# Hybrid decoder layer: masked level copies split by pairs of heads between VectorE and ScalarE, and an out gate moved to GpSimd

### What does this kernel compute?

```python
log_a = log_sigmoid(gate_lr @ w_gate_up + b_gate) / GLA_TAU
b = cumsum(log_a)                          # within a chunk
A[i, j] = sum(q[i] * k[j] * exp(b[i] - b[j])) for i >= j
o = A @ v + (q * exp(b)) @ state           # state: running sum of decayed k^T v
y_gla = rmsnorm(o) * silu(out_gate)
x = x + concat(y_swa, y_gla, y_mem) @ w_out
```

### What was edited?

Three plain rectangles (all of level 0, and the two blocks of level 1) are copied without a mask. The heads are taken as two pairs: VectorE copies the first pair's plain parts and then its five masked levels; ScalarE copies the plain parts of the second pair behind its copy of the first turn, and VectorE then takes the second pair's five masked levels. The second turn waits for the first pair alone. On TensorE the scores of the next block's second half now stand ahead of the turn of the keys, and on ScalarE the copy of the turned keys stands behind that of the second turn. The out gate, tanh(x) * x + x, was one pass of VectorE and is two passes of GpSimd for all blocks but the last.

```diff
+        PLAIN = ((0, HEAD, HEAD, 2 * HEAD, 0), (0, HEAD // 2, HEAD // 2, HEAD, 1),
+                 (HEAD, 3 * HEAD // 2, 3 * HEAD // 2, 2 * HEAD, 1))
+        MASKED_LEVELS = range(2, SPLITS)
+        TAKEN_FIRST = len(PLAIN) + len(MASKED_LEVELS)
+        TAKEN = TAKEN_FIRST + len(MASKED_LEVELS)
+
+        def plain_level(n, heads, piece):
+
+            row, row_end, col, col_end, l = piece
+            at = l * HEAD + (row if l else 0) // 2
+            return (A_T[n % 2][row:row_end, heads, col:col_end],
+                    ps[row:row_end, LEVEL_BANK + heads.start:LEVEL_BANK + heads.stop, at:at + col_end - col])
...
                 elif u == 1:
-                    pe.wait_ge(level_taken, SPLITS * (n + 1))
+                    pe.wait_ge(level_taken, TAKEN * n + TAKEN_FIRST)
...
                 if more:
+                    scores(pe, 1, n + 1)
                     turn_k_hat(n)
-                    scores(pe, 1, n + 1)
                 gla_out(n)
...
+            def copy_levels(n):
+                act.wait_ge(level_ready, n + 1)
+                act.wait_ge(diag_set, n + 1)
+                for piece in PLAIN:
+                    to, got = plain_level(n, slice(2, 4), piece)
+                    nc.scalar.activation(to, got, ACT.Copy).then_inc(level_copied, 1)
...
                 pt_copy(0, n)
+                copy_levels(n)
                 if more:
                     gate_decays(n + 1)
-                    k_hat_copy(n)
...
                 pt_copy(1, n)
+                if more:
+                    k_hat_copy(n)
...
-                for l in range(SPLITS):
...
-                    nc.vector.copy_predicated(to, mask, got).then_inc(level_taken, 1)
-                    if n == NB - 1 and l == 2:
+                for heads in (slice(0, 2), slice(2, 4)):
+                    if heads.start == 0:
+                        for piece in PLAIN:
+                            to, got = plain_level(n, heads, piece)
+                            nc.vector.tensor_copy(to, got).then_inc(level_taken, 1)
+                    else:
+                        dve.wait_ge(level_copied, levels_copied(n))
+                    for l in MASKED_LEVELS:
...
+                        nc.vector.copy_predicated(to, mask, got).then_inc(level_taken, 1)
+                    if n == NB - 1 and heads.start == 0:
                         mem_denominators(n)
...
-                    if n:
-                        gate_out(n - 1)
                     gate_edges(dve, n + 1)
...
+            def gate_out(n):
+                pool.wait_ge(out_gate_tanh, n + 1)
+                nc.gpsimd.tensor_tensor(tanh_of(n), tanh_of(n), ggT[:, :, blk(n)], ALU.mult).then_inc(pool_product, 1)
+                pool.wait_ge(pool_product, GLA_OUT + n + 2)
+                nc.gpsimd.tensor_tensor(ggT[:, :, blk(n)], ggT[:, :, blk(n)], tanh_of(n), ALU.add).then_inc(out_gate_ready, 1)
...
                     log_low(nc.gpsimd, n + 2)
+                if n:
+                    gate_out(n - 1)
```

More of the change, by code:

```diff
@@ L215, in build @@
         NCONST = len(consts)
+        level_copied = x_landed[7]
         h_hi_ready = sem("h_hi_ready")
@@ L1705, in build, with levels_copied @@
         SHIFTS = 6
+        PLAIN = ((0, HEAD, HEAD, 2 * HEAD, 0), (0, HEAD // 2, HEAD // 2, HEAD, 1),
[8 more added lines that the diff above has]
+                    ps[row:row_end, LEVEL_BANK + heads.start:LEVEL_BANK + heads.stop, at:at + col_end - col])
+        def levels_copied(n):
+            return 16 + len(PLAIN) * (n + 1)
         def unit_count(u, n):
@@ L1884, in turn_k_hat @@
                 pe.wait_ge(edge_ready, n + 1)
-                pe.wait_ge(level_taken, SPLITS * (n + 1))
+                pe.wait_ge(level_taken, TAKEN * (n + 1))
                 nc.tensor.transpose(ps[:, VALUE_BANK, 0:P], edges[:, n % 2, 1, :], ident[:, :]).then_inc(k_hat_turned, 1)
@@ L2101, in take_levels @@
                 dve.wait_ge(diag_set, n + 1)
-                for l in range(SPLITS):
[L2103 to L2110, removed]
-                    nc.vector.copy_predicated(to, mask, got).then_inc(level_taken, 1)
-                    if n == NB - 1 and l == 2:
+                for heads in (slice(0, 2), slice(2, 4)):
[6 more added lines that the diff above has]
+                    for l in MASKED_LEVELS:
+                        c = P >> (l + 1)
+                        a = HEAD // c
+                        to = A_T[n % 2][:, heads, :].rearrange("p h (a u c) -> p h a u c", u=2, c=c)[:, :, :, 1, :]
+                        mask = masks[:, l, :].rearrange("p (a c) -> p a c", c=c).unsqueeze(1).to_broadcast([P, 2, a, c])
+                        got = ps[:, LEVEL_BANK + heads.start:LEVEL_BANK + heads.stop, l * HEAD:(l + 1) * HEAD].rearrange(
+                            "p h (a c) -> p h a c", c=c)
+                        if heads.start == 0:
+                            dve.wait_ge(level_taken, TAKEN * n + len(PLAIN) + l - 2)
+                        elif l > 2:
+                            dve.wait_ge(level_taken, TAKEN * n + TAKEN_FIRST + l - 2)
+                        nc.vector.copy_predicated(to, mask, got).then_inc(level_taken, 1)
+                    if n == NB - 1 and heads.start == 0:
                         mem_denominators(n)
@@ L2142, in mix_vector @@
                 more = n + 1 < NB
-                if not more:
-                    gate_out(n - 1)
                 denominators(dve, 1, n)
```

### What did one profiled run look like?

How to read it: one execution, slowest core, us unless ns; L and a number is a source line. 1 busy time by engine, 2 the same in 40 slices (tenths; PEclk the granted TensorE clock), 3 DMA queues, 4 the chain that set the end, 5 groups by cost and what they waited for, 6 DMA issues and landing times.

```text
span 1684.3 us, 25103 instructions
## 1 busy us (share of the span) xinstructions
PE 1669.6 (99%) x8399; PEld 1371.7 (81%) x8399; DVE 1115.4 (66%) x1581; ACT 728.0 (43%) x1378; POOL 558.8 (33%) x471
## 2 busy tenths in 40 slices
PE   9999999999999999999989999999999999999999
PEld 7888888888888889888766787888888888888887
DVE  7965555555489588458888945985555555569664
ACT  6433333333344465333378723443333333344442
POOL 0444445554130135012267422355444444310000
PEclk9999999999999999999999999999999999999999
DMA  7342222233774532120100123123333223584434
GB/s 215 81 144 94 100 100 93 100 106 116 260 262 144 163 94 88 63 85 17 38 2 2 64 75 138 38 106 107 118 112 112 93 93 106 188 281 148 145 99 165
DMA packets 101790, 191.73 MB, mean 114 GB/s; under 512 B 11539, under 2 KB 14068, under 8 KB 101708
## 3 DMA queue, kind: packets, MB, share of 16 engines
q1 hardware_dynamic: 100624, 188.50, 33.1%
q0 software_dynamic: 848, 2.10, 0.9%
q10 hardware_dynamic: 236, 0.06, 0.0%
HBM read 139.76 MB, written 50.86 MB: 113 GB/s over the span
## 4 chain that ended last, share of the span: by engine, by line
PE 96%; DVE 2%; DMA 1%; ACT 0%; issue 0%; SPq 0%; DVEq 0%; ACTq 0%
PE ps L57 30%; PE ps L59 30%; PE ps L58 30%; DVE A_T L2111 2%; PE ps L1879 1%; PE ps L1864 1%; PE ps L1916 1%; PE ps L1755 1%; DMA xT<-in_x 1%; PE ps L1931 1%; PE ps L1832 0%; PE ps L1902 0%; PE ps L1413 0%; PE ps L1415 0%; PE ps L1458 0%
## 5 line engine op out<-in xcount | busy, mean ns | idle before, releaser
L523 DVE TENSOR_TENSOR ring<-w_raw,ring 128x512 fp32r<-128x512 f32 x240 | 238.2, 1008 | 219.6 <-ACT ring L518 219.5
L57 PE MATMUL ps<-hiT,ring 128*128 128x512 f32 x672 | 261.5, 389 | 0.2 <-issue 0.2
L59 PE MATMUL ps<-hiT,ring 128*128 128x512 f32 x672 | 261.4, 389 | 0.0
L58 PE MATMUL ps<-loT,ring 128*128 128x512 f32 x640 | 249.0, 389 | 0.0
L57 PE MATMUL ps<-down_ring 128*128 128x512 f32 x616 | 239.6, 389 | 0.0
L58 PE MATMUL ps<-down_ring 128*128 128x512 f32 x616 | 239.6, 389 | 0.0
L59 PE MATMUL ps<-down_ring 128*128 128x512 f32 x616 | 239.6, 389 | 0.0
L57 PE MATMUL ps<-hiB,ring 128*128 128x512 f32 x576 | 224.8, 390 | 0.3 <-DVE loB L388 0.3
L59 PE MATMUL ps<-hiB,ring 128*128 128x512 f32 x576 | 224.1, 389 | 0.0
L518 ACT ACTIVATE ring<-w_raw 128x512 fp32r<-128x512 f32 x240 | 150.5, 628 | 169.7 <-PE ps L59 164.2
L897 ACT ACTIVATE down_ring<-down_raw 128x512 fp32r<-128x512 f32 x176 | 108.8, 629 | 224.1 <-DMA down_raw<-act_dram 180.0
(11 more groups left out here) (302 smaller groups left out, 3010.6 us busy)
## 6 DMA issues: line engine op xcount, KB each, us to landing
down_raw<-act_dram SPq DMA_DIRECT2D x154, 256.0 KB, 2.6
w_raw<-in_w_gate SPq DMA_DIRECT2D x88, 256.0 KB, 3.2
w_raw<-in_w_up SPq DMA_DIRECT2D x88, 256.0 KB, 3.3
act_dram<-actT SPq DMA_DIRECT2D x88, 256.0 KB, 2.0
act_dram<-act SPq DMA_DIRECT2D x66, 256.0 KB, 2.0
wd<-in_w_down SPq DMA_DIRECT2D x44, 256.0 KB, 5.0
wd_mirrored<-in_w_down SPq DMA_DIRECT2D x33, 256.0 KB, 4.6
p_raw<-in_w_proj SPq DMA_DIRECT2D x15, 512.0 KB, 3.7
```

The costliest lines, as they stand in the source:

```text
L57: nc.tensor.matmul(out, w_hi, x_hi, start=first, stop=False, skip_group_check=resumed)
L58: nc.tensor.matmul(out, w_hi, x_lo, start=False, stop=False, skip_group_check=resumed)
L59: return nc.tensor.matmul(out, w_lo, x_hi, start=False, stop=last, skip_group_check=resumed)
L523: nc.vector.tensor_tensor(ring[:, e % RING, 1, :], op_source(e), ring[:, e % RING, 0, :].bitcast(F32), ALU.subtract).then_inc(op_ready, 1)
```

### What were the times without the change?

| | before |
|---|---|
| time, median of 3 | 1686.32 us (1685.08 to 1686.6) |
| the profiled execution: time, span | 1686.28 us, 1684.3 us |
| TensorE matmul busy | 1669.6 us, 99% of the span |
| VectorE busy | 1115.4 us, 66% |
| ScalarE busy | 728.0 us, 43% |
| GpSimd busy | 558.8 us, 33% |
| chain that ended last: TensorE, VectorE | 96%, 2% |
| busy from 838 to 962 us (the mix): PE, DVE, ACT, POOL | 115.00, 108.31, 100.42, 77.82 us of 124 |
| granted TensorE clock there | 0.99 |

### Did it help?

The kernel needs nearly the same time, 0.2% more.

| | before | after |
|---|---|---|
| time, median of 17 runs each | 1686.58 us (1684.27 to 1688.14) | 1689.41 us (1688.65 to 1690.55) |
| ratio, 95% interval | | 1.002 [1.0013, 1.0026] |
| span of the profiled execution | 1684.3 us | 1687.4 us |
| VectorE busy over the span | 1115.4 us | 1122.0 us |
| ScalarE busy | 728.0 us | 732.8 us |

What follows compares the result with a forecast made beforehand. The prediction took TensorE as the bound. Six blocks at about -0.1 us, the first at -0.7 and the last at +0.4 summed to about -0.9 of 1686.3 us: 1685.4 us, range 1682.8 to 1688.4.

Steps and rivals of the forecast that it cites:

- GpSimd has room for it: worth nothing by itself: Out gate moved from VectorE to GpSimd: GpSimd has room for it, and the move gains nothing by itself.
- behind this chain: On VectorE the out gate follows bias, maximum, shift, exponentials, memory turn copy and memory values; 0.69 us to spare there.
- The wait of the second turn returns little: TensorE's second turn: at most 5.8 us over seven blocks returns; next scores, held by decays, start about 0.35 us sooner.
- The level copies by pairs: VectorE's masked levels: half passes take two thirds of whole ones, about 4.5 us for 3.88; blocks gain 0.05-0.25 us or nothing.
- First and last block: First block, with the longest wait (1.9 us), -0.7 us; last block, whose output waits for both pairs, +0.4 us.
- The middle six: Six blocks at about -0.1 us each.
- The rival named as the strongest way to a slower time: Dear half passes or late ScalarE plain parts: VectorE's levels 5.2 us, about 1690 us; slower by over 0.2% had chance 0.10.

### Why was the prediction wrong?

**The main cause: the out gate's two passes on GpSimd stand where they hold up VectorE, in a kernel whose VectorE has no time left to be held up.** With the gate back on VectorE and all else of the change kept, the kernel took 1685.79 us beside 1686.08 for the kernel before, against 1689.41 beside 1686.58 with the whole change. With the same two passes on GpSimd but earlier in the block, beside VectorE's copies out of PSUM, it took 1686.31. In the slow blocks VectorE's shift of four columns takes 0.66 us for 0.17 and its edges 0.95 for 0.42; the shift ends 0.02 us behind a GpSimd pass, the edges 0.29. That is 0.49 + 0.53 us more, less the gate's own 0.42: 0.60 us by the lengths of the passes, which overlap a little. By their starts it is 0.69: from the shift to the low halves of the outputs VectorE takes 2.80 us, for 2.11 with the gate on VectorE. Four of the six middle blocks grew by 0.70 to 0.86 us over that kernel, the fifth by 0.47. The sixth did not: GpSimd has no halves of the log decays left to make there, so its gate passes came earlier, the edges were not held (0.41 us), and the block took 14.72 us where the one ahead of it took 15.28.

The Trainium skill, "SBUF — State Buffer", section "Who interferes with whom", says that VectorE and GpSimd share one pair of ports as an exclusive lock, that a VectorE instruction with two SBUF inputs contends with a GpSimd one that reads SBUF, and that a `tensor_scalar` in a two-port mode does too. The edges (0.95 us) agree with it, and so does the shift (0.66 us) if it runs in such a mode, which no run here shows. It also says that with at most one SBUF input and no such mode there is no contention; the masked copies, which take their data from PSUM and a mask from SBUF, agree (3.78 us for ten, beside GpSimd's passes).

**The step that failed: "GpSimd has room for it: worth nothing by itself", with the gate put "behind this chain".** It counted whether GpSimd had time, not what its passes do to VectorE, and it set the gate behind the chain through the exponentials without following the next one: second shift, product for the queries, edges, low halves of the two outputs, next levels. In the kernel before, VectorE had 0.27 us to spare on that chain: the levels started 1.51 us behind the first of the low halves, and 1.24 us is what it takes where TensorE waits for them. TensorE's new wait of 4.8 us stands at its end.

Taken by itself the sentence even held: with the gate alone moved, the kernel took 1686.4 us, no change. VectorE was held there as well (net 0.34 us), but TensorE's levels waited only 0.21 us for it. The sum added the two halves of the change as if each had the spare time of the kernel before. The level split uses it up: with the gate on VectorE the levels start 1.24 us behind the low halves. The shift is also held longer in the changed kernel, by 0.49 us for 0.23, as it starts earlier in the GpSimd pass. Separately the two halves are worth -0.31 and +0.32 us of the mix (single traces), together +2.86.

**The wait of the second turn returns little: right.** It was forecast that the scores behind the turn would wait for the decays. They do, for 0.65 us in a block, 4.2 us in all, and the turn had waited 5.8. These scores start 6.65 us after a block's levels for 6.97 before: 0.32 us sooner, where 0.35 was forecast. Less of it is left behind them: in the kernel with the gate on VectorE the output of the linear attention starts 7.97 us after the levels for 8.04 before, 0.07 us sooner, with the turn of the keys now between the scores and it.

**The level copies by pairs: right.** Two thirds of a whole pass for half the elements was the estimate, 304 of 446 ns the measurement; 4.5 us for the levels was forecast, 4.44 measured. A block was to gain 0.05 to 0.25 us or nothing by it. With the gate on VectorE the memory values start 12.21 us after the levels for 12.28 before, but the next levels, which wait for VectorE's other chain, start 14.55 us after them for 14.52: nothing.

**First and last block: right in kind, both too small.** The first block was to gain 0.7 us and gained 1.45; the last was to lose 0.4 and lost 0.57. The middle six were to gain 0.6 in all; with the gate on VectorE they lost 0.58, most of it (0.51) in the last of them, and with the whole change 3.74. The rival named as the strongest way to a slower time, late or dear level copies, gave about the right time (1690 us) by luck: VectorE's levels took 4.44 us and not the 5.2 that it needed.

### What carries over to other kernels?

Before work is moved from VectorE to GpSimd, look at which VectorE passes will run beside it: in this kernel those that take both operands from SBUF, and small `tensor_scalar` passes, were held until about the end of a GpSimd pass, so that a pass of 0.17 us cost 0.66. Put the GpSimd work beside VectorE's copies out of PSUM instead, as here, where it cost nothing (1686.31 us beside 1686.08). Look for such passes in the trace of the kernel before: four columns that take 0.42 us in one place and 0.17 in another are a sign. And where a change has two halves that both lean on the same spare time of one engine, do not add their prices: follow every chain of that engine that ends at the busiest one, and take the spare time off once: here 0.27 us of it hid the cost of either half.

### What was not expected of the hardware?

A held pass shows no idle time: the record of the pass itself grows, on both engines. GpSimd's second gate pass is recorded with 1.60 us beside VectorE's product for the queries (1.08 us) and with 0.72 alone. Four columns on VectorE (`sink_shift`) took 0.15 us alone and up to 0.89 beside GpSimd's product for the keys (2.10 us). Busy shares are thus too high where the two engines meet: of the 1.61 us of a block's shift and edges (0.66 + 0.95), 1.02 was waiting.
